# The sample tile's output projection in two halves of the array's columns

**Trace summary.** The page is one execution under the profiler, slowest core; times in us unless marked ns, Lnnn a source line. Parts: engine busy times, 40 slices in busy tenths (PEclk is TensorE's granted clock), DMA queues, the critical chain, the costliest instruction groups (busy, mean ns, idle before and its releaser), DMA issues.

```text
span 1149.7 us, 15537 instructions
## 1 busy us (share of the span) xinstructions
PE 984.5 (86%) x6562; PEld 781.8 (68%) x6562; DVE 419.0 (36%) x783; ACT 211.1 (18%) x461; POOL 170.4 (15%) x267
## 2 busy tenths in 40 slices
PE   1999999999997768887998996499999999999900
PEld 1678888887675547676854446487888788788700
DVE  6533453556468554645334334600000000000057
ACT  3322122133123211111111101011111111111111
POOL 8000000002573051211210000100000000000043
PEclk9999999999997667966578995599999999999965
DMA  9132222222011111000045008568998998899051
GB/s 257 55 109 56 59 70 54 57 56 56 1 40 40 40 28 38 1 1 1 1 169 178 36 37 315 188 248 301 347 347 300 347 348 318 329 347 345 20 202 64
DMA packets 99283, 166.79 MB, mean 145 GB/s; under 512 B 15260, under 2 KB 46464, under 8 KB 99232
## 3 DMA queue, kind: packets, MB, share of 16 engines
q1 hardware_dynamic: 89524, 139.34, 35.1%
q0 software_dynamic: 5040, 18.09, 4.7%
q10 hardware_dynamic: 4668, 8.63, 2.1%
HBM read 146.86 MB, written 19.20 MB: 144 GB/s over the span
## 4 chain that ended last, share of the span: by engine, by line
PE 79%; DVE 11%; ACT 2%; issue 1%; DMA 1%; POOL 1%; POOLq 0%; ACTq 0%; DVEq 0%
PE banks L2036 20%; PE banks L1619 14%; PE banks L2050 10%; PE banks L1614 6%; PE banks L1961 6%; PE banks L2019 1%; DVE arena L1324 1%; PE banks L1623 1%; PE banks L1811 1%; PE banks L1801 1%; PE banks L1810 1%; PE banks L1977 1%; DVE arena L1470 1%; PE banks L1692 1%; PE banks L1691 1%
## 5 line engine op out<-in xcount | busy, mean ns | idle before, releaser
L2036 PEld LDWEIGHTS banks<-arena 128*128 128x128 f32 x2048 | 233.5, 194 | 8.7 <-issue 7.2
L2036 PE MATMUL banks<-arena 128*128 128x128 f32 x2048 | 233.8, 277 | 1.2 <-ACT arena L946 1.2
L1619 PE MATMUL banks<-arena 128*128 128x288 f32 x704 | 175.0, 409 | 0.7 <-ACT arena L724 0.7
L1619 PEld LDWEIGHTS banks<-arena 128*128 128x128 f32 x704 | 133.3, 191 | 37.0 <-ACT arena L724 0.8
L1506 DVE TENSOR_TENSOR arena<-arena,banks 128x256 f32<-128x256 f32 x32 | 13.5, 421 | 336.4 <-ACT arena L959 336.4
L2050 PE MATMUL banks<-arena 128*128 128x512 f32 x256 | 112.5, 592 | 0.0
L2050 PEld LDWEIGHTS banks<-arena 128*128 128x128 f32 x256 | 47.4, 190 | 53.6 <-issue 53.6
L632 POOL DMA_INDIRECT arena<-x_rows,arena x17 | 16.1, 945 | 425.7 <-PE banks L2019 296.7
L1961 PE MATMUL banks<-arena 128*128 128x512 f32 (+1 forms) x160 | 72.4, 612 | 4.6 <-ACT arena L911 4.6
L1614 PE MATMUL banks<-arena 128*128 128x128 f32 (+1 forms) x640 | 74.0, 276 | 0.0
L1614 PEld LDWEIGHTS banks<-arena 128*128 128x128 f32 (+1 forms) x640 | 71.9, 181 | 1.7
(11 more groups left out here) (456 smaller groups left out, 1361.3 us busy)
## 6 DMA issues: line engine op xcount, KB each, us to landing
arena<-we_gate SPq DMA_DIRECT2D x16, 2048.0 KB, 9.9
arena<-we_up SPq DMA_DIRECT2D x16, 2048.0 KB, 16.1
arena<-we_down SPq DMA_DIRECT2D x16, 2048.0 KB, 14.1
arena<-w_in SPq DMA_DIRECT2D x30, 512.0 KB, 4.0
y_slots<-arena ACTq DMA_DIRECT2D x16, 512.0 KB, 7.1
arena<-w_out SPq DMA_DIRECT2D x1, 4096.0 KB, 12.9
arena<-x_prompt SPq DMA_DIRECT2D x4, 512.0 KB, 8.1
x_kept<-arena SPq DMA_DIRECT2D x4, 512.0 KB, 6.2
```

The costliest lines, as they stand in the source:

```text
L1619: ins = pe.matmul(out[:, c], w[:, k, :], xT[:, k, c], start=k == 0, stop=k == KD - 1)
L2036: ins = pe.matmul(dst[:, 256 * g_ + 128 * f2:256 * g_ + 128 * f2 + CAP], w[:, k, 128 * f:128 * f + 128], xsT[p_][:, k, :], start=k == 0, s ...
```

**Old kernel.**

| quantity | value |
|---|---|
| time, median of 3 runs | 1149.56 us (1144.96 to 1157.35) |
| profiled execution, own time | 1151.54 us |
| its span | 1149.7 us |
| TensorE busy | 984.5 us, 86% of the span |
| VectorE busy | 419.0 us, 36% |
| share of TensorE in the chain that ended last | 79% |
| line 1961 (output projection) in that chain | 6% of the span |
| VectorE has normalised prompt tile 3 | 678.35 us |
| VectorE starts reading the sample tile's banks | 687.35 us |
| TensorE starts the first expert | 738.91 us |

**Task.**

```python
ALPHA = (2 * DEPTH) ** 0.25
# in mixer_block: h_a, h_b are (rows, 512) each, w_out is (1024, 1024)
y = jnp.concatenate([h_a, h_b], axis=-1) @ w_out
# in reference, for x_prompt (512 rows) and x_sample (8 x 8 = 64 rows)
mix, new_st = mixer_block(x, *st, w_in[l], ...)
x = layer_norm(ALPHA * x + mix, ln1_g[l], ln1_b[l])
x = layer_norm(ALPHA * x + moe(x, w_router, b_router, ...), ln2_g[l], ln2_b[l])
```

**Modification.** For the sample tile the two halves of the output's columns go to the same bank: half `q` to its partitions 64q to 64q + 63. The loop over `q` is inside the loop over `k`. VectorE reads the second half from partitions 64 to 127 while its other operand and its output are in partitions 0 to 63. The four prompt tiles are as before.

```diff
                 for q in range(2):
-                    b_ = 2 * (i % 2) + q
+                    mixed = bank[2 * (i % 2) + q][0:n, :] if i < PT else bank[2 * (i % 2)][64 * q:64 * q + 64, :]
                     yq = y[:, 512 * q:512 * q + 512]
-                    ins = dve.scalar_tensor_tensor(out=yq, in0=yq, scalar=ALPHA, in1=bank[b_][0:n, :], op0=ALU.mult, op1=ALU.add)
+                    ins = dve.scalar_tensor_tensor(out=yq, in0=yq, scalar=ALPHA, in1=mixed, op0=ALU.mult, op1=ALU.add)
...
-                for q in range(2):
+                if i == PT:
                     for k in range(KD):
-                        ins = pe.matmul(bank[2 * (i % 2) + q][0:n, :], hT[k // 4][:, k % 4, cols(i)], wout[:, k, 512 * q:512 * q + 512], start=k == 0, stop=k == KD - 1)
+                        for q in range(2):
+                            ins = pe.matmul(bank[2 * (i % 2)][64 * q:64 * q + 64, :], hT[k // 4][:, k % 4, cols(i)], wout[:, k, 512 * q:512 * q + 512], start=k == 0, stop=k == KD - 1)
+                else:
+                    for q in range(2):
+                        for k in range(KD):
+                            ins = pe.matmul(bank[2 * (i % 2) + q][0:n, :], hT[k // 4][:, k % 4, cols(i)], wout[:, k, 512 * q:512 * q + 512], start=k == 0, stop=k == KD - 1)
```

**After the run.** Change in run time: -0.77%.

| quantity | before | after |
|---|---|---|
| time, median of 13 runs each | 1154.86 us | 1143.52 us |
| ratio after/before | | 0.9923, 95% interval 0.9897 to 0.9949 |
| profiled execution, own time | 1151.54 us | 1143.22 us |
| its span | 1149.7 us | 1141.4 us |
| TensorE busy | 984.5 us, 86% | 974.3 us, 85% |

The change makes the kernel faster, by 8.9 us of 1154.86 (1154.86 x 0.0077), with 5.9 to 11.9 us from the interval. Three disturbed runs (1174.63 and 1178.91 us before, 1168.88 us after) are in the medians but not in the ratio.

What follows compares the result with a forecast made beforehand. TensorE was taken to bound this stretch, projection straight into routing. Pairing was to gain 7.0 us, the clock to take some 1 to 2 us back; it put around 6.5 us as remaining: 1143 us, range 1135 to 1152.

Steps and rivals of the forecast that it cites:

- The overlap of the column halves: Sample tile's projection: matmuls in different column halves overlap, 16 pairs at 0.434 us, 6.9 in place of 13.88 us, 7.0 gained.
- two passes starting together in a line of the kernel before: Line 1931, alternating partition halves: pairs start together at 596.5, 597.4, 598.3 us, about 0.88 us a pair at clock 0.50.
- One bank or two: Sample projection's output: line 1931 writes two banks, the change one, in separate partitions; no difference expected.
- All of it on the path: Behind the sample projection: tile 4's reads and normalisation, routing and first experts' loads all move up with the 7.0 us gained.
- VectorE ready 8.9 us before the old projection's end: Ahead of routing: VectorE is no limit, having normalised the last prompt tile at 678.35 us, 8.9 us before the projection ended.
- the expert loop bound by TensorE at the full clock: Expert loop behind routing: bound by TensorE at the full clock, so it gives nothing of the gain back.
- The clock's share: The 13.4 us behind the projection, mean clock 0.70: a shorter busy stretch may bring the fall earlier, 1 to 2 us lost.
- The strongest way to a slower kernel: Half-filled array drops the clock to 0.50 at once: 16 pairs take 13.9 us, the 13.4 us behind 18.8; 1155 us.
- The size: Whole kernel: around 6.5 us gained, 1143 us, 0.6% faster; within 1% has chance 0.86.

**Why the prediction was right.**

**The overlap of the column halves, 7.0 us: right, and the main cause.** The prediction took 16 pairs at 0.434 us in place of 32 passes (a float32 matmul stands in the trace as two passes). Measured: the sample tile's projection went from 13.88 to 7.02 us, 6.86 us of the difference of 8.3 us between the two profiled spans. That the halves of the array's columns make it is shown by two kernels with the new order of passes and two banks: with both halves of the output in partitions 0 to 63 the projection stayed at 13.88 us and the kernel at 0.9989 of the time before (0.9958 to 1.002), and with the second half in partitions 64 to 127 the projection took 7.02 us. The halves must also be mixed in the stream: with all passes of one half ahead of the other's it took 12.22 us and the kernel 1.0003 (0.9982 to 1.0024). The evidence from which the prediction read it, two passes starting together in a line of the kernel before at half the clock, carried over to a full clock. The Trainium skill says, in TensorEngine Tiling (Array Packing), Theoretical Speedup, that a dimension of 64 or less allows up to two times; the traces agree, 13.88 / 7.02 = 1.98.

**One bank or two: right that it makes no difference to TensorE.** With a bank for each half the projection took 7.02 us as well, in one execution.

**All of it on the path: right in the traces, not settled by the times.** The prediction let everything behind the projection move up, with VectorE ready 8.9 us before the old projection's end (9.0 us by its times, 678.35 and 687.32 us). The routing matmuls followed directly on the projection before and after, VectorE had finished the tile ahead 2.1 us before the shortened projection ended (676.81 against 678.92 us), and the first expert started 7.60 us earlier (731.31 in place of 738.91 us). With the paired projection computed twice, 64 passes in 13.88 us, the trace behind it was that of the kernel before within 0.02 us up to the first expert. The time of that kernel, 0.9973 of the one before (0.9932 to 1.0013), holds both no gain and one of some us, so it settles nothing. The prediction also called the expert loop bound by TensorE at the full clock. The clock was 0.85 in the first expert's gate and up products before, 0.88 after, and 0.97 from there to 30 us before the end.

**The clock's share, 1 to 2 us lost: feared too large.** The clock stayed at 1.00 through the shortened projection and had a mean of 0.69 in the 13.4 us behind it, in place of 0.70. It fell to 0.50 5.1 us behind the projection's end in place of 5.4. The routing took 0.33 us more, the first expert's gate and up products 0.56 us less. The strongest way to a slower kernel that the prediction saw, a fall to 0.50 at once, did not happen.

**The size: a gain of 6.5 us forecast, 8.9 us measured, with 5.9 to 11.9 us from the interval.** Forecast and measurement agree, and 1143 us stands beside 1143.52. A part of that closeness is luck: the forecast was counted down from 1149.56 us, while the kernel before came to 1154.86 us over 13 runs. The sum was not followed to its end either, since 7.0 us less the 1 to 2 us for the clock leaves 5 to 6 us and not 6.5. In the profiled pair the sum is known: 6.86 us is the change's; 1.54 us arose ahead of it, where both kernels run the same program, 0.90 us of that in the first prompt tile's projection (15.67 in place of 16.57 us), into which the clock rose to 1.00 after 3.9 us in place of 5.2; behind the projection 0.80 us is lost up to the first expert and 0.70 us gained after. Whether the 2 us between 6.9 and 8.9 are more than scatter is open. The projection's start alone varied from 669.59 to 697.58 us over the profiled executions of kernels that are the same up to there.

**What to carry to other kernels.**

A matmul whose stationary side has 64 columns left room here for a second one at the same time. If there is a second product of that width that is free to run, put its output in the other 64 partitions and issue the two in alternation: here that took the projection from 13.88 to 7.02 us. As TensorE was the chain, the kernel gained too, by 8.9 us (5.9 to 11.9). Strict alternation isn't needed (blocks of two matmuls took 7.07 us), but long blocks lose it (8.90 us with blocks of four, 12.22 us with one half behind the other). Look first in the profile for a line that already writes to both partition halves: pairs of passes that start together show beforehand that the halves overlap.

**What the runs showed of the hardware that was not expected.**

- Passes (two to a float32 matmul) of different column halves overlap though they are not neighbours in the stream. With sixteen passes of one half ahead of sixteen of the other, four ran side by side around the border (12.22 us, 1.66 less than 13.88); with blocks of eight passes, three borders saved 4.98 us (8.90 us); with blocks of four passes the overlap was complete but for 0.05 us (7.07 us). The Trainium skill states in TensorE: Matmul & The Clock Gate, The mechanism, that matmuls start in the order of the program. These runs differ from it: starts in strict order would have left 12.6 us with blocks of eight passes (13.88 - 3 x 0.43), and with sixteen ahead of sixteen the recorded starts put the second half's first pass, read by its length of 643 ns among passes of 592 ns, at 679.93 us and the first half's last at 681.21. The measurement decides.
- How soon TensorE's clock falls behind the projection was not the same in all kernels. It fell to 0.50 5.0 to 5.6 us behind the projection's end in six traces, 3.3 us behind it with one half behind the other, and 3.6 us behind it with blocks of four matmuls. The routing and the turns behind the projection, 96 matmul records in each, took 13.2 to 13.7 us in the six, and 15.35 and 15.05 us in the two. Both are single executions, and whether those orders cause it or chance does was not tried. The clock also moved where nothing was changed: it rose 3.9 us into the first prompt tile's projection in the changed kernel and 5.2 us into it in the kernel before. In the trace with one half behind the other a local gain of 1.66 us was lost in that way.
- VectorE's two reads of the sample tile's banks took 1.38 to 1.39 us in all six kernels where the second comes from partitions 64 to 127, and 1.28 us in the two where both come from partitions 0 to 63. In the changed kernel TensorE was at the routing meanwhile, so this 0.1 us is not in its chain there.
